# Residual added by TensorE in PSUM, and the right half of ff2 in two quarter banks for all chunks

## The chip, the cores and the metric

One Trainium2 chip, all 8 cores of it, four on each of its two dies. Every core runs the same program on its own 128 rows of the sequence and reads the whole set of weights. The time is the device time in microseconds of the slowest core. The profiled execution is one more run, in which a trace of every core is kept; its span (first to last instruction) is a little shorter than its time.

## The reference

One block of a streaming encoder on x (1024 rows, D = 1024), all in fp32. Cut to what matters here:

```
xn = rmsnorm(x, norm_mix_g);  proj = xn @ w_in                    # 1024 x 2048: h, gate_b, gate_c, v
y  = concat(gate_b * causal_conv3(gate_c * h),  pooled(v))        # mixers
x  = x + y @ w_out
xn = rmsnorm(x, norm_mlp_g)
hid = square(relu(xn @ w_ff1))                                     # 1024 x 4096
x  = x + hid @ w_ff2                                               # 4096 x 1024
out = rmsnorm(x, norm_final_g)          # x * rsqrt(mean(x*x) + EPS) * g
```

## The kernel before

**Tiles.** A core holds its 128 rows as partitions. Weights stream from HBM in 79 pieces (`PIECES`) of one, two or four blocks of 128 rows by 512 columns, 176 blocks in all, into a ring of 32 blocks (`raw`). An fp32 product is made of three products of a reduced type (fp32r): ScalarE copies a landed piece, rounded, into `w_hi` (`split_hi`, L425), VectorE subtracts to get the rest, `w_lo` (`split_lo`, L542), and TensorE multiplies hi by hi, hi by lo and lo by hi (`products`, L802). A block of 512 columns so costs three wide products. `w_hi` and `w_lo` are rings of 20 blocks. The low split of a piece frees its place in `raw`, and SP then issues another transfer.

**Order.** v, h, c, b, out, then the MLP in eight chunks of 512 hidden columns. ff1 of chunk c makes a 128x512 tile; ScalarE does relu and square; TensorE transposes it (four fp32 transposes, L859); ScalarE and VectorE split it into `hidden(c, False)` and `hidden(c, True)`. ff2 of a chunk has a left half (n = 0, columns 0 to 511) and a right half (n = 1), of two pieces each. The order is ff1(1), ff2(0), ff1(2), ff2(1), ff1(3), ff2(2), ff1(4), ff2(3), ff1(5), ff1(6), ff1(7), ff2(4), ff2(5), ff2(6), ff2(7). ff1(4) is pieces 42 to 45, ff2(3) pieces 46 to 49 (48 and 49 its right half), ff1(5) begins with piece 50, ff1(7) ends with piece 61, and ff2(7) is pieces 74 to 78. Every engine's program is written out by hand in the order of the pieces; extra operations stand behind fixed pieces ("if n == ..."). Semaphores join the engines.

**The norm of the MLP is put off.** ff1 runs on x times the norm's gain without 1/rms. Because of the squared relu, the result of ff2 then needs a factor 1/mean(x²), `inv_mean[:, 2:3]`, made by VectorE behind piece 47 (L580, L585, L688). `meansq[:, 2:3]` is its inverse.

**ff2 in PSUM.** The left half of all chunks adds up in bank 1, the right half of chunks 0 to 5 in bank 3. The right half of chunks 6 and 7 is computed in products of 256 columns into two quarter banks, 0 and 2 (`quarter_pass`, L817), so that its first half is done earlier at the very end. The last piece comes as two half-width pieces (77 and 78).

**The end.** When chunk 5 is done, VectorE adds bank 3 to x (L608). At the end it adds bank 1 (L697) and then the quarters (L702), each times inv_mean. ScalarE squares the left half and quarter 0 with a running sum (L523), VectorE squares quarter 1 (L709). Small steps follow (L713, L717), the square root on ScalarE (L527) and three VectorE steps (L720 to L726) to `final_rstd`. `gain` is the final norm's gain spread over all partitions (made by VectorE at L681, behind piece 45). GpSimd multiplies the left half by the gain (L411), ScalarE scales it by final_rstd (L531) and issues its transfer; VectorE makes the two quarters (L730), and SP issues theirs (L363).

Other fp32 products, not split: the pool sums (L884, L886) and the pool maps (L895), 128 columns or 16 each. Each shows as two instructions in the trace, and a transpose as one.

## Time and profile before

| | us |
|---|---|
| median of 3 runs | 160.61 (160.60 to 161.53) |
| profiled execution | 160.67 |
| its span, slowest core (6) | 158.7 |
| spans of the eight cores | 158.0, 158.0, 157.5, 156.9, 157.9, 157.1, 158.7, 158.6 |
| TensorE matmul busy | 149.0 (94% of the span) |
| VectorE busy | 129.1 (81%) |
| ScalarE busy | 117.6 (74%) |
| GpSimd busy | 10.3 (6%) |
| chain that ended last | PE 86%, DMA 4%, DVE 3%, ACT 2% |
| DMA | 47.77 MB, 301 GB/s in the mean |

Every time of the trace is from this one profiled execution, so sums are made against 160.67 us and the span of 158.7. PE is TensorE's matmul, DVE VectorE, ACT ScalarE, POOL GpSimd, SP SyncE. The granted TensorE clock was 0.985 to 0.994 of full speed on all cores. Matmuls overlap, so the duration of one (0.39 us for 512 columns) is more than its distance to the next.

### The profile page before, as it was taken

To read this page: it belongs to the slowest core of one execution; us is meant where nothing else is said; L and a number is where in the kernel's file an instruction comes from. 1 tells how busy PE (TensorE), PEld (TensorE's weight loads), DVE (VectorE), ACT (ScalarE), POOL (GpSimd) and SP (SyncE) were. 2 spreads that over 40 slices of the span, in tenths; PEclk is the share of its full clock that TensorE was granted. 3 is DMA by queue.
4 is the path that set the end of the run, shared out by engine and by line. 5 is a ranking of instruction groups with operands and counts; after the bars stand their busy time and mean duration, and the time that the engine had idled before them with its cause. 6 is when DMAs were issued, how large, how long until landed. Compare 5 with 4: busy or idle time off the path is not lost.

```text
span 158.7 us, 2640 instructions; the slowest of 8 cores (156.9 to 158.7 us)
## 1 busy us (share of the span) xinstructions
PE 149.0 (94%) x710; PEld 122.0 (77%) x710; DVE 129.1 (81%) x154; ACT 117.6 (74%) x151; POOL 10.3 (6%) x26
## 2 busy tenths in 40 slices
PE   6999999999999999999999999999999999999920
PEld 6768887888888887888888888867888888887810
DVE  0677885957999899999976896989798899996961
ACT  3387574879896877889697787899588998855541
POOL 4472004000000000000000000000000000000030
PEclk9999999999999999999999999999999999999996
DMA  4999999999999999999999999999999999995003
GB/s 127 240 306 336 333 304 374 328 337 349 330 355 326 345 351 328 349 339 293 308 349 326 335 363 332 357 337 332 347 344 338 336 339 340 286 313 172 5 0 132
DMA packets 9661, 47.77 MB, mean 301 GB/s; under 512 B 1072, under 2 KB 1456, under 8 KB 5808
## 3 DMA queue, kind: packets, MB, share of 16 engines
q1 hardware_dynamic: 9504, 47.35, 89.7%
q10 hardware_dynamic: 144, 0.26, 0.4%
q8 instruction: 6, 0.10, 0.3%
q14 instruction: 7, 0.06, 0.2%
HBM read 47.09 MB, written 0.52 MB: 300 GB/s over the span
## 4 chain that ended last, share of the span: by engine, by line
PE 86%; DMA 4%; DVE 3%; ACT 2%; issue 1%; SPq 1%; DVEq 0%; ACTq 0%
PE bank L802 70%; DMA raw<-weights 4%; PE bank L817 3%; PE bank L853 3%; PE bank L850 3%; PE bank L859 3%; DVE w_lo L542 2%; ACT w_hi L425 1%; PE bank L886 1%; PE bank L895 1%; PE bank L884 1%; PE bank L915 1%; PE bank L933 1%; PE bank L904 0%; ACT mixer L523 0%
## 5 line engine op out<-in xcount | busy, mean ns | idle before, releaser
L542 DVE TENSOR_TENSOR w_lo<-raw,w_hi 128x1024 fp32r<-128x1024 f32 (+2 forms) x79 | 104.4, 1351 | 17.2 <-ACT w_hi L425 16.2
L425 ACT ACTIVATE w_hi<-raw 128x1024 fp32r<-128x1024 f32 (+2 forms) x79 | 88.7, 1151 | 24.1 <-DMA raw<-weights 18.9
L802 PE MATMUL bank<-w_lo,xt_hi 128*128 128x512 f32 x104 | 31.9, 396 | 0.9 <-DVE w_lo L542 0.4
L802 PE MATMUL bank<-w_hi,xt_hi 128*128 128x512 f32 x104 | 32.5, 403 | 0.1
L802 PE MATMUL bank<-w_hi,xt_lo 128*128 128x512 f32 x104 | 31.3, 391 | 0.0
L802 PEld LDWEIGHTS bank<-w_lo,xt_hi 128*128 128x128 f32 x104 | 19.1, 188 | 6.8 <-issue 3.1
L802 PEld LDWEIGHTS bank<-w_hi,xt_lo 128*128 128x128 f32 x104 | 19.5, 188 | 4.3
L802 PEld LDWEIGHTS bank<-w_hi,xt_hi 128*128 128x128 f32 x104 | 18.5, 189 | 3.9 <-issue 0.7
L802 PE MATMUL bank<-w_lo,left_hi 128*128 128x512 f32 x64 | 19.5, 394 | 0.3 <-DVE w_lo L542 0.3
L802 PE MATMUL bank<-w_hi,left_hi 128*128 128x512 f32 x64 | 19.3, 394 | 0.0
L802 PE MATMUL bank<-w_hi,left_lo 128*128 128x512 f32 x64 | 19.2, 392 | 0.0
L802 PEld LDWEIGHTS bank<-w_lo,left_hi 128*128 128x128 f32 x64 | 11.7, 188 | 3.3 <-issue 0.9
L802 PEld LDWEIGHTS bank<-w_hi,left_lo 128*128 128x128 f32 x64 | 11.9, 188 | 2.5
L802 PEld LDWEIGHTS bank<-w_hi,left_hi 128*128 128x128 f32 x64 | 11.8, 188 | 2.5 <-issue 0.2
L411 POOL TENSOR_TENSOR mixer<-x_rows,mixer 128x512 f32<-128x512 f32 x1 | 1.3, 1276 | 125.0 <-DVE x_rows L697 125.0
L850 PE MATMUL bank<-w_hi,halo_t 128*128 128x512 f32 x24 | 7.4, 390 | 0.0
L853 PE MATMUL bank<-w_lo,halo_t 128*128 128x512 f32 x24 | 7.4, 390 | 0.0
L507 ACT ACTIVATE mixer<-bank 128x512 f32<-128x512 f32 x8 | 4.7, 589 | 2.1 <-PE bank L802 2.1
L865 PE MATMUL bank<-ones 128*128 128x128 f32 x20 | 4.6, 428 | 1.5 <-DVE ones L587 1.5
L510 ACT ACTIVATE hid<-mixer 128x512 f32<-128x512 f32 x8 | 5.0, 631 | 0.5
L865 PEld LDWEIGHTS bank<-ones 128*128 128x128 f32 x20 | 4.3, 331 | 1.4 <-issue 1.4
L853 PEld LDWEIGHTS bank<-w_lo,halo_t 128*128 128x128 f32 x24 | 4.5, 188 | 0.9
(105 smaller groups left out, 104.5 us busy)
## 6 DMA issues: line engine op xcount, KB each, us to landing
raw<-weights SPq DMA_DIRECT2D x30, 1024.0 KB, 20.4
raw<-weights SPq DMA_DIRECT2D x25, 512.0 KB, 15.7
raw<-weights SPq DMA_DIRECT2D x5, 256.0 KB, 7.4
raw<-head SPq DMA_DIRECT2D x1, 480.0 KB, 3.9
pool_map_head_sb<-pool_map_head SPq DMA_DIRECT2D x1, 320.0 KB, 15.6
raw<-x_t_rest SPq DMA_DIRECT2D x1, 256.0 KB, 7.3
out<-mixer SPq DMA_DIRECT2D x2, 128.0 KB, 2.4
out<-mixer ACTq DMA_DIRECT2D x1, 256.0 KB, 2.5
```

What stands on the lines that cost most here:

```text
L425: nc.scalar.activation(w_hi[:, in_split(n)], raw[:, in_raw(n, n + 1)], ACT.Copy).then_inc(w_hi_ready, 1)
L507: nc.scalar.activation(relu[c % 2], psum[BANK_FF1[c % 2]][:, :], ACT.Relu).then_inc(relu_ready, 1)
L510: nc.scalar.activation(hid[:, c % 2, :], relu[c % 2], ACT.Square).then_inc(hid_ready, 1)
L542: nc.vector.tensor_tensor(w_lo[:, in_split(n)], raw[:, in_raw(n, n + 1)], w_hi[:, in_split(n)].bitcast(F32), ALU.subtract).then_inc(w_lo_r ...
L802: done = nc.tensor.matmul(target(p), stationary, moving, start=first and i == 0, stop=last and i == 3 * p.nk - 1)
L817: done = nc.tensor.matmul(psum[BANK_LAST[q]][:, 0:QUARTER], block_of(p, kk)[activations == "lo"], (w_lo if weights == "lo" else w_hi)[:, a ...
L850: nc.tensor.matmul(psum[BANK_HALO[p.kind]][:, :], halo_t[:, p.k0 + kk, :], w_hi[:, split_block(n, kk)], start=first and kk == 0, stop=False)
L853: done = nc.tensor.matmul(psum[BANK_HALO[p.kind]][:, :], halo_t[:, p.k0 + kk, :], w_lo[:, split_block(n, kk)], start=False, stop=last and ...
L859: last = nc.tensor.transpose(psum[bank][:, j * T:(j + 1) * T], src[:, j * P:(j + 1) * P], ident[:, :])
L865: nc.tensor.matmul(psum[BANK_WARM][:, 0:P], ones[:, :], ones[:, :], start=True, stop=True)
L884: nc.tensor.matmul(psum[BANK_U][:, at], v_sb[:, at], bands[:, at], start=g == 0, stop=False)
L886: last = nc.tensor.matmul(psum[BANK_U][:, g * T:g * T + HALO], v_halo[:, g * P:(g + 1) * P], halo_bands[:, g * HALO:(g + 1) * HALO], start ...
```

## The change

- ff2's right half goes to the two quarter banks for all chunks; bank 3 is no longer used for ff2. Chunks 0 to 5 now run through `quarters_of` as chunk 6 did.
- Behind L688 VectorE makes `unnormed`, the identity times meansq[:, 2:3] (128x128, in `bands`, whose first use is over), and multiplies `gain` (128x1024) by inv_mean in place.
- TensorE adds the residual into the ff2 banks: `unnormed` as the stationary operand, x as the moving one, plain fp32, one product of 512 columns and two of 256, behind piece 49. The banks then hold ff2 + x * meansq, that is the new x divided by inv_mean. VectorE's four adds go.
- ScalarE squares all three parts straight from PSUM, scaled by inv_mean. VectorE makes the left half and quarter 0 times the new gain straight from PSUM (GpSimd's product goes); quarter 1 is made from PSUM with final_rstd at the end, quarter 0 then needs one more factor.
- The last products are put in another order: quarter 0 is finished before the last piece's products for quarter 1. The two output quarters are sent in the other order.

```diff
-BANK_FF2 = (1, 3)
-BANK_LAST = (0, 2)
+BANK_FF2 = 1
+BANK_QUARTER = (0, 2)
+        unnormed = bands[:, 0:T]
@@ sync
-            for i, at in enumerate(QUARTERS):
+            for i, at in enumerate(QUARTERS[::-1]):
@@ gpsimd
-            pool.wait_ge(gain_ready, 1)
-            pool.wait_ge(added, 1)
-            nc.gpsimd.tensor_tensor(result[:, wide(0)], x[:, wide(0)], gain[:, wide(0)], ALU.mult).then_inc(gained, 1)
@@ scalar
-            for i, at in enumerate((wide(0), QUARTERS[0])):
-                act.wait_ge(added, i + 1)
-                act.wait_ge(squared, 3 + i)
-                nc.scalar.activation(squares[:, at], x[:, at], ACT.Square,
-                                     accum_out=sumsq[:, 4 + i:5 + i]).then_inc(squared, 1)
+            act.wait_ge(inv_mean_ready, 2)
+            act.wait_ge(squared, 3)
+            act.wait_ge(piece_done, FF2_END[CHUNKS - 1][0] + 1)
+            nc.scalar.activation(squares[:, wide(0)], psum[BANK_FF2][:, :], ACT.Square,
+                                 scale=inv_mean[:, 2:3], accum_out=sumsq[:, 4:5]).then_inc(squared, 1)
+            for i, at in enumerate(QUARTERS):
+                act.wait_ge(quarter_done, i + 1)
+                act.wait_ge(squared, 4)
+                nc.scalar.activation(squares[:, at], psum[BANK_QUARTER[i]][:, 0:QUARTER], ACT.Square,
+                                     scale=inv_mean[:, 2:3], accum_out=sumsq[:, 5 + i:6 + i]).then_inc(squared, 1)
+            act.wait_ge(squared, 6)
             act.wait_ge(part_mean_ready, 2)
-            act.wait_ge(last_squared, 1)
@@ vector, in the loop over the pieces
-                if n == FF2_END[CHUNKS - 3][1] + 2:
-                    dve.wait_ge(inv_mean_ready, 2)
-                    dve.wait_ge(piece_done, FF2_END[CHUNKS - 3][1] + 1)
-                    nc.vector.scalar_tensor_tensor(x[:, wide(1)], psum[BANK_FF2[1]][:, :], inv_mean[:, 2:3],
-                                                   x[:, wide(1)], ALU.mult, ALU.add).then_inc(all_but_last_added, 1)
                     nc.vector.reciprocal(inv_mean[:, 2:3], meansq[:, 2:3]).then_inc(inv_mean_ready, 1)
+                    dve.wait_ge(ident_ready, 1)
+                    nc.vector.tensor_scalar_mul(unnormed, ident[:, :], meansq[:, 2:3]).then_inc(unnormed_ready, 1)
+                    dve.wait_ge(gain_ready, 1)
+                    dve.wait_ge(inv_mean_ready, 2)
+                    nc.vector.tensor_scalar_mul(gain, gain, inv_mean[:, 2:3]).then_inc(gain_scaled, 1)
@@ vector, at the end
-            dve.wait_ge(piece_done, FF2_END[CHUNKS - 1][0] + 1)
-            nc.vector.scalar_tensor_tensor(x[:, wide(0)], psum[BANK_FF2[0]][:, :], inv_mean[:, 2:3],
-                                           x[:, wide(0)], ALU.mult, ALU.add).then_inc(added, 1)
-            dve.wait_ge(all_but_last_added, 1)
-            for i, at in enumerate(QUARTERS):
-                dve.wait_ge(quarter_done, i + 1)
-                nc.vector.scalar_tensor_tensor(x[:, at], psum[BANK_LAST[i]][:, 0:QUARTER], inv_mean[:, 2:3],
-                                               x[:, at], ALU.mult, ALU.add).then_inc(added, 1)
-            dve.wait_ge(added, 3)
-            nc.vector.scalar_tensor_tensor(squares[:, QUARTERS[1]], x[:, QUARTERS[1]], 1.0, x[:, QUARTERS[1]], ALU.mult, ALU.mult,
-                                           accum_out=sumsq[:, 6:7]).then_inc(last_squared, 1)
+            dve.wait_ge(gain_scaled, 1)
+            nc.vector.tensor_tensor(result[:, wide(0)], psum[BANK_FF2][:, :], gain[:, wide(0)], ALU.mult).then_inc(gained, 1)
+            nc.vector.tensor_tensor(result[:, QUARTERS[0]], psum[BANK_QUARTER[0]][:, 0:QUARTER], gain[:, QUARTERS[0]],
+                                    ALU.mult).then_inc(gained, 1)
-            dve.wait_ge(gain_ready, 1)
-            for at in QUARTERS:
-                nc.vector.scalar_tensor_tensor(result[:, at], x[:, at], final_rstd[:, :], gain[:, at],
-                                               ALU.mult, ALU.mult).then_inc(scaled, 1)
+            nc.vector.scalar_tensor_tensor(result[:, QUARTERS[1]], psum[BANK_QUARTER[1]][:, 0:QUARTER], final_rstd[:, :],
+                                           gain[:, QUARTERS[1]], ALU.mult, ALU.mult).then_inc(scaled, 1)
+            dve.wait_ge(gained, 2)
+            nc.vector.tensor_scalar_mul(result[:, QUARTERS[0]], result[:, QUARTERS[0]], final_rstd[:, :]).then_inc(scaled, 1)
@@ tensor
+            def add_residual():
+                pe.wait_ge(unnormed_ready, 1)
+                nc.tensor.matmul(psum[BANK_FF2][:, :], unnormed, x[:, wide(0)], start=False, stop=False)
+                for q, at in enumerate(QUARTERS):
+                    nc.tensor.matmul(psum[BANK_QUARTER[q]][:, 0:QUARTER], unnormed, x[:, at], start=False, stop=False)
@@ last_products
                 for step in ("hi hi", "lo hi"):
                     quarter_pass(first, 0, step)
-                for q in range(len(QUARTERS)):
-                    quarter_pass(whole, q, "hi lo")
+                quarter_pass(whole, 0, "hi lo")
+                quarter_pass(first, 0, "hi lo").then_inc(quarter_done, 1)
                 for step in ("hi hi", "lo hi"):
                     quarter_pass(second, 1, step)
-                quarter_pass(first, 0, "hi lo").then_inc(quarter_done, 1)
+                quarter_pass(whole, 1, "hi lo")
                 quarter_pass(second, 1, "hi lo").then_inc(quarter_done, 1)
@@ the loop over the pieces
-                elif p.kind == "ff2" and p.c == CHUNKS - 2 and p.n == 1:
-                    quarters_of(n).then_inc(piece_done, 1)
+                elif p.kind == "ff2" and p.n == 1:
+                    quarters_of(n).then_inc(piece_done, 1)
+                    if n == FF2_END[3][1]:
+                        add_residual()
```

## Rows read from the trace of the kernel before

**Rows 1.** View of the cores: span and mean granted TensorE clock.
```profile
core 4: 157.9 us, clock 0.986
...
core 6: 158.7 us, clock 0.992
core 7: 158.6 us, clock 0.989
```
**Rows 2.** Chain that ended last, core 6: start us, length us, what.
```profile
38.24 0.89 PE bank L895 x8
...
98.04 0.44 PE bank L859 x4
...
110.09 0.44 PE bank L859 x4
...
141.99 2.87 PE bank L817 x24
...
148.77 2.64 PE bank L817 x22
```
**Rows 3.** The same chain on core 7.
```profile
99.57 10.92 PE bank L802 x48
...
142.39 0.95 PE bank L817 x8
...
148.80 2.65 PE bank L817 x22
```
**Rows 4.** The same chain on core 2.
```profile
142.39 2.87 PE bank L817 x24
...
148.01 2.65 PE bank L817 x22
```
**Rows 5.** Timeline of TensorE, core 4: start us, length us, engine, line, operation.
```profile
142.38 0.64 PE L817 MATMUL bank<-w_hi,xt_hi 128*128 128x256 f32 x4
...
148.40 0.63 PE L817 MATMUL bank<-w_hi,xt_hi 128*128 128x256 f32 x4
```
**Rows 6.** Groups of VectorE by form, core 6: busy us, mean ns, idle before.
```profile
L542 DVE TENSOR_TENSOR w_lo<-raw,w_hi 128x1024 fp32r<-128x1024 f32 x61 | 72.6, 1223 | 13.7 <-ACT w_hi L425 12.8 <-PE bank L802 0.7
...
L590 DVE TENSOR_SCALAR xt_hi<-raw 128x128 fp32r<-128x128 f32 x2 | 0.7, 397 | 3.8 <-DMA raw<-head 3.8
```
**Rows 7.** Timeline of core 6 around the reciprocal of L688.
```profile
101.46 1.24 DVE L681 STREAM_TRANSPOSE mixer<-raw 128x1024 f32<-128x1024 f32 x1
...
106.65 5.76 DVE L542 TENSOR_TENSOR w_lo<-raw,w_hi 128x1024 fp32r<-128x1024 f32 x5
...
108.03 0.70 PE L802 MATMUL bank<-w_lo,left_hi 128*128 128x512 f32 x2
```
**Rows 8.** Timelines of VectorE and TensorE, core 4, same place.
```profile
107.25 4.63 DVE L542 TENSOR_TENSOR w_lo<-raw,w_hi 128x1024 fp32r<-128x1024 f32 x4
...
108.65 0.68 PE L802 MATMUL bank<-w_lo,left_hi 128*128 128x512 f32 x2
```
**Rows 9.** Timelines of VectorE and TensorE, core 7, same place.
```profile
106.47 4.63 DVE L542 TENSOR_TENSOR w_lo<-raw,w_hi 128x1024 fp32r<-128x1024 f32 x4
...
108.51 0.61 PE L802 MATMUL bank<-w_lo,left_hi 128*128 128x512 f32 x2
```
**Rows 10.** Timeline of core 6 from the last products to the root.
```profile
151.11 0.52 PE L817 MATMUL bank<-w_lo,xt_hi 128*128 128x256 f32 x3
...
151.51 0.88 DVE L702 SCALAR_TENSOR_TENSOR x_rows<-bank,inv_mean,x_rows 128x256 f32<-128x256 f32 x2 [0.47 <-PE bank L817]
...
152.14 0.42 ACT L523 ACTIVATE mixer<-x_rows 128x256 f32<-128x256 f32 x1 [0.23 <-DVE x_rows L702]
...
152.46 0.19 ACT L523 ACTIVATION_READ_ACCUMULATOR mixer<-x_rows 128x1 f32 x1
...
153.15 0.29 ACT L527 ACTIVATE root<-sumsq,part_mean 128x1 f32<-128x1 f32 x1 [0.50 <-DVE part_mean L713]
```
**Rows 11.** Waits of core 6: us in all, times, longest us.
```profile
ACT mixer L507 <- PE bank L802: 2.1, 2, 1.7
```

More of the change, by code:

```diff
@@ L257, in build @@
         hid_transposed, hid_hi_ready, hid_lo_ready = sem("hid_transposed"), sem("hid_hi_ready"), sem("hid_lo_ready")
-        quarter_done, all_but_last_added = sem("quarter_done"), sem("all_but_last_added")
-        last_squared = sem("last_squared")
-        added, gained, scaled, scaled_first = sem("added"), sem("gained"), sem("scaled"), sem("scaled_first")
+        quarter_done, unnormed_ready, gain_scaled = sem("quarter_done"), sem("unnormed_ready"), sem("gain_scaled")
+        gained, scaled, scaled_first = sem("gained"), sem("scaled"), sem("scaled_first")
         final_rstd_ready = sem("final_rstd_ready")
@@ L748, in target @@
                     return psum[BANK_FF1[p.c % 2]][:, :]
-                return psum[(BANK_OUT if p.kind == "out" else BANK_FF2)[p.n]][:, :]
+                return psum[BANK_OUT[p.n] if p.kind == "out" else BANK_FF2][:, :]
             def first_last(p):
@@ L755, in first_last @@
                 if p.kind == "ff2":
-                    return p.c == 0 and p.k0 == 0, p.c == CHUNKS - 1 - 2 * p.n and p.k0 + p.nk == JB
+                    return p.c == 0 and p.k0 == 0, p.c == CHUNKS - 1 and p.k0 + p.nk == JB
                 return p.k0 == 0, p.k0 + p.nk == KB
@@ L816, in quarter_pass @@
                     at = split_block(n, 0, kk * QUARTER, QUARTER) if p.quarter is not None else split_block(n, kk, q * QUARTER, QUARTER)
-                    done = nc.tensor.matmul(psum[BANK_LAST[q]][:, 0:QUARTER], block_of(p, kk)[activations == "lo"],
+                    done = nc.tensor.matmul(psum[BANK_QUARTER[q]][:, 0:QUARTER], block_of(p, kk)[activations == "lo"],
                                             (w_lo if weights == "lo" else w_hi)[:, at],
-                                            start=p.c == CHUNKS - 2 and p.k0 == 0 and kk == 0 and step == "hi hi",
+                                            start=p.c == 0 and p.k0 == 0 and kk == 0 and step == "hi hi",
                                             stop=p.quarter == q and kk == blocks - 1 and step == "hi lo")
                 return done
+            def add_residual():
[3 more added lines that the diff above has]
+                    nc.tensor.matmul(psum[BANK_QUARTER[q]][:, 0:QUARTER], unnormed, x[:, at], start=False, stop=False)
             def quarters_of(n):
```

2 lines of the change are left out of this document (1 added, 1 removed).

## The prediction, made before the changed kernel was run

> **What bounds the kernel now.** The page came first: the chain that ended last lies almost wholly on TensorE. A modelled busy share can hide waits, so I read the spans of the cores [rows 1] and then the chains of single cores, piece by piece. On core 7, 48 products of 512 columns follow each other in 10.92 us, 0.2275 us each, with no hole [rows 3]. The same stretch on core 6, from one group of four transposes to the next, takes 110.09 − 98.04 = 12.05 us, where 0.44 + 10.92 = 11.36 would do: 0.69 us of waiting for split weights around 106 us [rows 2, 3].
>
> The second place to look at is the end of the stream. From the start of ff2's right half of chunk 6 to the last 24 quarter products lie 24 quarter products and 12 wide ones. On core 2 that distance is 148.01 − 142.39 = 5.62 us, all of it work [rows 4]. On core 6 it is 148.77 − 141.99 = 6.78, on core 7 148.80 − 142.39 = 6.41, on core 4 148.40 − 142.38 = 6.02 [rows 2, 3, 5]. So TensorE waits there 1.16, 0.79 and 0.40 us for weights that have only just landed, and on core 2 not at all. The kernel is bound by TensorE's own work; the slower cores carry up to 1.16 us (core 6 with the 0.69 above 1.85 us) of waits in which more TensorE work would cost nothing. The metric is the slowest core: 6 and 7 end within 0.1 us of each other, core 4 0.8 us earlier [rows 1].
>
> Third is the tail: from the last product to the end hardly anything overlaps, so a step there counts in full on every core.
>
> **Half of ff2 in quarter banks.** For chunks 0 to 5 the right half's 12 wide products become 24 quarter ones (chunks 6 and 7 have them already). 24 quarter products take 2.87 us [rows 2], 12 wide ones 10.92 / 4 = 2.73 [rows 3]: +0.14 us a chunk, 0.84 us for six. Three of these (0.42) come before the wait at 106 us, one (chunk 3) around it, two after it. It is TensorE work in a row; only a wait can hide it.
>
> **The residual as a product.** One product of 512 columns and two of 256, both operands plain fp32, between ff2 of chunk 3 and ff1 of chunk 5. The trace has no fp32 product that wide. Its fp32 products of 128 columns appear as two instructions each: the four pool maps (L895) are 8 instructions in 0.89 us, 0.111 each [rows 2]. If columns set this, 1024 columns are 8 × 2 = 16 such instructions, 1.78 us. If each instruction's weight load sets it, and columns cost what they do in the other products, it is 2 × (0.2275 + 2 × 0.12) = 0.93 us. I take 1.78, since L895 is the only one of these rows whose products have this operand type, and keep 0.93 as the lower end; no row speaks for more than 1.78. TensorE's new wait for `unnormed` has nothing late behind it: that tile is there at some 107.5 us, and TensorE comes to it after 110. The Trainium skill (FP8 and Floating Point Precision, TensorE Precision Notes) says that true fp32 takes four passes through the array; by it and the prices above the residual would be 4 × (0.2275 + 2 × 0.12) = 1.87 us, and the sum 0.1 us more. It is the rule that speaks against this change, and it speaks for the upper end.
>
> **VectorE's two new operations.** They stand behind the reciprocal of L688 and ahead of the low split of piece 48. Queued behind them are the low splits from 48 on; TensorE waits for split 48 with the third pass of chunk 3's right half. A tensor_scalar of 128x128 took 0.40 us (L590), the nearest row for `unnormed` [rows 6]. For scaling the gain, 128x1024 from SBUF to SBUF, the rows give 0.40 (same form, an eighth of the columns) and 1.24 (L681, same tile and size, another operation) [rows 6, 7]. Neither is nearer, so I take the middle, 0.82. Operations in a row start 0.10 us before the one ahead has ended (five splits of 1.22 in 5.76 us [rows 6, 7]). Delay of split 48: 0.40 + 0.82 − 0.20 = 1.02 us; ends 0.60 and 1.44. The Trainium skill (VectorE: DVE Perf Modes, The perf-mode tier table) gives fp32 tensor_scalar within SBUF its doubled rate, 1227 ns for 2048 columns; by it 1024 are some 0.69 us, an estimate, and the delay 0.89. No row of before shows it; the sum would fall by 0.13.
>
> Who has cover for that? On core 6 split 48 ended at 106.65 + 1.22 = 107.87 and its product began at 108.03 [rows 7]; on core 4 at 108.47 and 108.65 [rows 8]. These two have none. On core 7 it ended at 107.69 and the product began at 108.51 [rows 9]: less a hand-over of 0.16 that is 0.66 us of room, and the quarter products ahead add 0.42 + 0.05, so 1.13, just enough for 1.02.
>
> **Edits that cost nothing.** VectorE's early add of the right half (in chunk 7's time) goes from a queue that waits for landings there anyway. GpSimd's gain product lay beside the square root's chain. The last low splits have to be ready earlier, because the new order ends quarter 0 after 16 of the 24 products; TensorE comes there 2 us later than now, which covers it. SP sends quarter 1 ahead of quarter 0: the same two transfers, in the order in which they are now made. VectorE's later splits free the ring of landed weights later, but its transfers are issued many microseconds before they are needed.
>
> **The tail.** Now: the last three products start at 151.11, 151.23 and 151.35, and each takes 0.28, so the last ends at 151.63. VectorE has quarter 0 first (151.51) and quarter 1 behind it, squares that, and the square root begins at 153.15 [rows 10]: 1.80 us after the last product's start. New: ScalarE squares quarter 1 straight from PSUM. It starts 0.28 + 0.12 after the last product's start (the hand-over that quarter 0 has now: 151.11 + 0.28 to 151.51), its sum is read 0.32 + 0.19 = 0.51 later (152.14 to 152.65), and a hand-over of some 0.2 leads to the root: 1.11 us. Gain 0.69, say 0.70 us. Quarter 0 ends 8 products, 0.96 us, earlier, so its square and VectorE's two gain products fit in front. From the root on both kernels do the same steps. Bounds: 0.80 if the hand-over within ScalarE costs half; nothing, if the sums read from PSUM take as much longer as they save.
>
> **The sum, core by core.** Core 6: the 0.42 before 106 us vanishes in the 0.69 wait; the product behind split 48 is 1.02 late; + 0.09 for the rest of that chunk's quarters, + 1.78, + 0.28; less the 1.16 at the end: + 2.01. With the tail 158.7 + 2.01 − 0.70 = 160.0. Core 4: the same 3.17 less 0.40: 157.9 + 2.77 − 0.70 = 160.0. Core 7: 0.84 + 1.78 − 0.79 = 1.83: 158.6 + 1.83 − 0.70 = 159.7. The slowest is at 160.0, 1.3 us over 158.7. The profiled execution took 160.67 us with that span, 0.06 above the median of the three runs (160.61). Forecast: 160.67 + 1.3 = 162.0 us, 0.9% more.
>
> **Rivals.** *Slower: VectorE's insertion at full price.* At 1.24 us for the gain, cores 4 and 6 are 0.42 later: 162.4. It then also matters that ScalarE, which makes the high splits, waits for TensorE before ff1's relus. It did so twice already, 1.7 us at the longest [rows 11]; with TensorE 3 us later it waits longer, and the high splits behind come in a bunch. I price this at 0.4 us, a third of a split: 162.8; with the tail's gain halved 163.2. Place: splits 48 to 53 and 64 to 70. It decides (over 1% slower, 162.2) once the gain's scaling takes more than about 1 us. For it: cores 4 and 6 have no room at split 48. Against: behind it TensorE takes 6 × 0.2275 = 1.36 us a piece and VectorE 1.13, so the delay is made up. The skill's rate above speaks against it too.
>
> *A cheap residual.* If the fp32 products take 0.93 us, all cores are 0.85 earlier: 161.1. For it: nothing in the rows separates weight load from columns. Against: L895's two instructions a product.
>
> *The added work is hidden.* If landings set the end on every core, only the tail's gain is left: 160.67 − 0.70 = 160.0. For it: the waits on cores 4, 6, 7. Against: core 6 waits 1.85 us in all and is given 0.42 + 3.17, and core 2 has no wait at the end [rows 4].
>
> **Chances.** Forecast (161.5 to 162.3) 0.50; insertion at full price (up to 163.2) 0.32; cheap residual (160.9 to 161.5) 0.10; hidden 0.05; above 163.2 0.03. A measurement here tells a change from none at about 1%, so 159.0 to 162.2 is the same. Faster by over 1% needs more than the tail can give: 0.01. Same: 0.43 of the forecast's 0.50, the cheap residual and most of hidden, 0.57. Slower: 0.42. Range 161.0 to 163.2: the forecast, the slower rival and most of the cheap one.
>
> **What the changed profile would show.** The residual's products: six instructions, 1.7 to 1.8 us in all (0.9 for the cheap rival). Quarter products 0.12 us apart in chunks 0 to 5. `unnormed` at 0.35 to 0.40 and the gain at 0.7 to 0.9 us; low split 48 ends at some 109 us on the cores without room, its product right behind it. No wait of TensorE in the last 36 products of the slow cores. The root 1.1 us after the last product's start. The cores' spans closer together than now, near 160. The forecast is wrong if the landings themselves move, or if the waits lie on other cores in another run.

## The result, and the profile after

The changed kernel takes 161.89 us in the median of seven runs (161.56 to 162.03); the kernel before, on the same chip, 160.61 (160.55 to 161.53, seven runs). The ratio is 1.008, with a 95% interval of 1.0055 to 1.0106: 0.9 to 1.7 us slower. That is clear of no change, and in its middle less than the 1% that the prediction took for the least that can be told. In some executions the cores of one die show a lower granted clock and take longer; here and below the ratios and the means of the spans leave those out, while the medians are of all. The profiled execution took 161.68 us, its slowest cores 160.1. Before it was 160.67 and 158.7 [rows 1].

The view of the cores, of the changed kernel (span, mean granted clock of TensorE):
```profile
core 2: 159.7 us, clock 0.994
...
core 4: 159.3 us, clock 0.996
...
core 6: 160.1 us, clock 0.991
core 7: 160.1 us, clock 0.989
```
The clock is as before (0.989 to 0.996), so the time is not from there. The spread over the eight cores is 1.5 us (158.6 to 160.1), where it was 1.8.

The chain that ended last, core 6 (start, length, what):
```profile
109.31 2.15 PE bank L811 x16
111.46 0.86 PE bank L820 x2
112.32 0.86 PE bank L822 x4
113.19 0.44 PE bank L860 x4
...
139.91 2.87 PE bank L811 x24
142.78 2.75 PE bank L796 x12
145.53 2.87 PE bank L811 x24
148.40 2.75 PE bank L796 x12
151.15 2.88 PE bank L811 x24
```
L820 and L822 are the residual's products: two instructions in 0.86 us for 512 columns, four in 0.86 for twice 256, 1.72 us in all. At the end, from chunk 6's right half to the last 24 quarter products lie 151.15 − 145.53 = 5.62 us. That is the length of the work alone, as core 2 had it before [rows 4]; core 6 had 6.78 [rows 2]. Its 1.16 us of waiting for weights are gone, and core 7 (5.62 too) has lost its 0.79. The same two rows that bound the stretch before the end, the transposes at 113.19 and the right half of chunk 6 at 145.53, are 32.34 us apart; before they were 141.99 − 110.09 = 31.90 [rows 2]. Ahead of 109.31 this chain does not lie on TensorE: it goes over VectorE's scaling of the gain (from 107.28) and split 48 (from 107.95), and further back over one transfer of weights (80.49 to 101.01).

The same chain on core 7, around the new products:
```profile
100.39 8.20 PE bank L796 x36
108.58 2.87 PE bank L811 x24
111.46 0.86 PE bank L820 x2
112.32 0.86 PE bank L822 x4
```
36 wide products at 0.228 us, then 24 quarter ones in 2.87, with no hole: this core had room for VectorE's two new operations, called its insertion from here on. Core 6 had none, as its timelines of VectorE and TensorE show (an entry in brackets is the idle time before an instruction, and what ended it):
```profile
106.98 0.16 DVE L685 RECIPROCAL inv_mean<-meansq 128x1 f32<-128x1 f32 x1
107.08 0.29 DVE L687 TENSOR_SCALAR bands_sb<-ident,meansq 128x128 f32<-128x128 f32 x1
107.28 0.75 DVE L690 TENSOR_SCALAR mixer<-mixer,inv_mean 128x1024 f32<-128x1024 f32 x1
107.95 5.76 DVE L544 TENSOR_TENSOR w_lo<-raw,w_hi 128x1024 fp32r<-128x1024 f32 x5
...
108.09 0.63 PE L811 MATMUL bank<-w_hi,left_lo 128*128 128x256 f32 x4
109.31 0.71 PE L811 MATMUL bank<-w_lo,left_hi 128*128 128x256 f32 x4 [0.59 <-DVE w_lo L544]
```
From the reciprocal to split 48 there are 107.95 − 106.98 = 0.97 us, where the reciprocal alone took 0.17 (split 48 began at 106.65 on this core before [rows 7]). The split is 0.80 later, and TensorE, which would have gone on at 108.09 + 0.48 = 108.57, goes on at 109.31: 0.74 us of waiting. Core 1 waits 0.52 us there, the other six less than 0.1.

The tail, timeline of core 6 (TensorE's last product is the fourth of those at 153.38 and starts at 153.74; L529 is the square root):
```profile
153.21 0.47 ACT L525 ACTIVATE mixer<-bank,inv_mean 128x256 f32<-128x256 f32 x1 [1.19 <-PE bank L811]
...
153.38 0.64 PE L811 MATMUL bank<-w_lo,xt_hi 128*128 128x256 f32 x4
...
154.17 0.47 ACT L525 ACTIVATE mixer<-bank,inv_mean 128x256 f32<-128x256 f32 x1 [0.39 <-PE bank L811]
154.54 0.19 ACT L525 ACTIVATION_READ_ACCUMULATOR mixer<-bank,inv_mean 128x1 f32 x1
...
154.88 0.29 ACT L529 ACTIVATE root<-sumsq,part_mean 128x1 f32<-128x1 f32 x1
```
The root begins 1.14 us after the last product's start, where [rows 10] had 1.80; on all eight cores it is 1.14 or 1.15 now and was 1.79 or 1.80. From the root to the end it is 5.08 us in the mean of the cores, 5.22 before. So the tail gives back 0.65 + 0.14 = 0.79 us in the mean. The stream ahead of it has grown by more: the last product starts at 153.74 on core 6 (151.35 before [rows 10]), and in the mean of the eight cores at 153.27 instead of 150.84, 2.43 us later. 2.43 − 0.79 = 1.64 is what the mean span has grown by; the slowest core's has grown by 1.4.

### The profile page after: what moved, and what is told of

It reads as the page before. It is cut to its first block, busy times and chain, and to the rows that moved or that the text cites. A ratio compares the mean times of both kernels' runs of the same rounds, so it can differ in the third digit from the quotient of the medians.

```text
span 160.1 us, 2842 instructions; the slowest of 8 cores (158.6 to 160.1 us)
## 1 busy us (share of the span) xinstructions
PE 151.4 (95%) x788; PEld 127.5 (80%) x788; DVE 127.8 (80%) x152; ACT 117.6 (73%) x153; POOL 9.1 (6%) x25
## 4 chain that ended last, share of the span: by engine, by line
PE 70%; DMA 17%; DVE 3%; issue 3%; ACT 3%; DVEq 1%; SPq 1%; ACTq 0%
PE bank L796 47%; DMA raw<-weights 17%; PE bank L811 10%; PE bank L851 3%; PE bank L854 3%; DVE w_lo L544 2%; PE bank L860 2%; ACT w_hi L422 1%; PE bank L887 1%; ACT mixer L499 1%; PE bank L896 1%; PE bank L885 1%; PE bank L916 1%; PE bank L934 1%; PE bank L822 1%
## 5 line engine op out<-in xcount | busy, mean ns | idle before, releaser
L422 ACT ACTIVATE w_hi<-raw 128x1024 fp32r<-128x1024 f32 (+2 forms) x79 | 87.8, 1150 | 19.1 <-DMA raw<-weights 16.7
L796 PE MATMUL bank<-w_lo,left_hi 128*128 128x512 f32 x40 | 12.1, 396 | 0.0
L796 PE MATMUL bank<-w_hi,left_hi 128*128 128x512 f32 x40 | 11.9, 394 | 0.0
L796 PE MATMUL bank<-w_hi,left_lo 128*128 128x512 f32 x40 | 11.8, 393 | 0.0
L796 PEld LDWEIGHTS bank<-w_lo,left_hi 128*128 128x128 f32 x40 | 7.2, 188 | 2.0 <-issue 0.6
L796 PEld LDWEIGHTS bank<-w_hi,left_lo 128*128 128x128 f32 x40 | 7.4, 188 | 1.6
L796 PEld LDWEIGHTS bank<-w_hi,left_hi 128*128 128x128 f32 x40 | 7.3, 188 | 1.4
L811 PE MATMUL bank<-w_lo,left_hi 128*128 128x256 f32 x48 | 7.8, 285 | 0.6 <-DVE w_lo L544 0.6
L811 PE MATMUL bank<-w_hi,left_lo 128*128 128x256 f32 x48 | 7.7, 283 | 0.0
L811 PE MATMUL bank<-w_hi,left_hi 128*128 128x256 f32 x48 | 7.7, 282 | 0.0
L811 PEld LDWEIGHTS bank<-w_hi,left_hi 128*128 128x128 f32 x48 | 7.0, 190 | 0.5
L811 PEld LDWEIGHTS bank<-w_lo,left_hi 128*128 128x128 f32 x48 | 6.6, 191 | 0.8 <-issue 0.8
```

Source lines behind the costliest of these rows:

```text
L422: nc.scalar.activation(w_hi[:, in_split(n)], raw[:, in_raw(n, n + 1)], ACT.Copy).then_inc(w_hi_ready, 1)
L796: done = nc.tensor.matmul(target(p), stationary, moving, start=first and i == 0, stop=last and i == 3 * p.nk - 1)
L811: done = nc.tensor.matmul(psum[BANK_QUARTER[q]][:, 0:QUARTER], block_of(p, kk)[activations == "lo"], (w_lo if weights == "lo" else w_hi)[: ...
```

## The experiments

Twelve runs of nine kernels, four at a time on one chip, each set with its own executions of the kernel before. The mean of the eight cores' spans is given beside the time; it scatters less than the slowest core. With ± is twice its standard error.

| | us, median | ratio to before (95%) | mean of the eight spans |
|---|---|---|---|
| set 1: before | 168.88 | | 165.70 ± 0.10 |
| again (the change itself) | 169.74 | 1.0041 (1.0018 to 1.0064) | 167.09 ± 0.16 |
| no_residual | 168.36 | 0.9955 (0.9926 to 0.9985) | 165.46 ± 0.29 |
| wide_right | 169.70 | 1.0047 (1.0024 to 1.0070) | 166.69 ± 0.18 |
| gain_later | 169.42 | 1.0019 (0.9997 to 1.0041) | 166.99 ± 0.17 |
| set 2: before | 163.07 | | 159.57 ± 0.11 |
| tail_only | 162.22 | 0.9931 (0.9900 to 0.9962) | 158.88 ± 0.17 |
| last_quarter_only | 162.75 | 0.9989 (0.9959 to 1.0020) | 159.61 ± 0.22 |
| old_last_order | 163.58 | 1.0028 (1.0003 to 1.0053) | 160.79 ± 0.08 |
| wide_right_again | 163.85 | 1.0041 (1.0008 to 1.0073) | 160.46 ± 0.18 |
| set 3: before | 160.55 | | 157.82 ± 0.08 |
| again_2 (the change itself) | 162.07 | 1.0100 (1.0055 to 1.0145) | 159.70 ± 0.19 |
| gain_later_2 | 161.66 | 1.0058 (1.0034 to 1.0083) | 159.39 ± 0.10 |
| wide_gain_later | 160.79 | 1.0006 (0.9980 to 1.0032) | 158.49 ± 0.10 |
| last_quarter_b | 160.50 | 0.9994 (0.9967 to 1.0021) | 157.78 ± 0.09 |

### Set 1: the whole change, and three parts of it undone

**again** is the changed kernel once more, as the partner of the other three.

> The changed kernel itself, once more, as the yardstick for the kernels run beside it. Expected 161.9 us, 0.8% over before, as measured first; a ratio outside 1.004 to 1.012 would mean that chips or sessions differ by more than the parts that are looked for.

**no_residual** leaves out the three residual products and nothing else.
```diff
-                    if n == FF2_END[3][1]:
-                        add_residual()
```


> The changed kernel without TensorE's three residual products (the residual x is left out of the result; all else stays, VectorE's two operations too). Theory (TensorE's own work sets the end on every core): the products took 0.86 + 0.86 = 1.72 us in the trace, and all of it comes back: 160.2 us, between 160.1 and 160.5, a bit less than all where landings become the limit again. Rival (the work fell into waits for landings and the loss came from elsewhere): under 0.9 us comes back, 161.0 or more.

**wide_right** computes the right half of chunks 0 to 5 in wide products again, into bank 3 (whose sum is dropped).
```diff
-                    quarters_of(n).then_inc(piece_done, 1)
+                    (quarters_of(n) if p.c == CHUNKS - 2 else products(n)).then_inc(piece_done, 1)
```


> The changed kernel with ff2's right half of chunks 0 to 5 in wide products into bank 3, as before the change (that bank's sum is left out of the result; the residual products stay). Theory: 72 wide products instead of 144 quarter ones save 6 x 0.14 = 0.84 us of TensorE, all of it on the path: 161.05 us (160.9 to 161.3). Rival (a quarter product costs nothing beyond its columns, or hides in waits): 161.7 to 161.9.

**gain_later** moves the scaling of the gain from behind piece 47 to behind chunk 5.
```diff
                 split_lo(n)
+                if n == FF2_END[CHUNKS - 3][1] + 2:
+                    dve.wait_ge(gain_ready, 1)
+                    dve.wait_ge(inv_mean_ready, 2)
+                    nc.vector.tensor_scalar_mul(gain, gain, inv_mean[:, 2:3]).then_inc(gain_scaled, 1)
```


> The changed kernel with the scaling of the gain moved from behind piece 47 to behind low split 71 (where VectorE's early add was before). Theory (the insertion costs 0.8 us, but only on a core whose low split 48 has no room, core 6 in the first profile, and cores 2 and 7 end as late without it): the slowest core gains little, 161.6 to 161.9 us; in the profile no wait of TensorE over 0.3 us at piece 48 on any core. Rival (the insertion sets the time of the slowest core): 0.5 to 0.8 us less, 161.1 to 161.4.

All kernels of this set, the one before too, ran at a lower granted clock, and so some 8 us longer. The windows of core 2 of again (the column after the brackets is the granted clock, as a share of 2.4 GHz and a mean of the stretch):
```profile
60.00:80.00 20.00, 20.00 (x100) 17.02 (x99) 19.09 (x22) 16.14 (x21) 0.00 (x0) 0.89 1.00 328
80.00:100.00 20.00, 20.00 (x95) 17.18 (x94) 15.14 (x15) 13.97 (x18) 0.00 (x0) 0.86 1.00 335
...
140.00:160.00 20.00, 20.00 (x129) 18.18 (x129) 17.44 (x17) 14.91 (x19) 0.00 (x0) 0.98 0.35 104
```
TensorE was busy for all 20 us of each of these windows, so here the clock was lower without a pause of TensorE's before it. Its chain shows it in the lengths:
```profile
92.23 9.45 PE bank L796 x36
...
105.09 8.71 PE bank L796 x36
113.80 3.20 PE bank L811 x24
117.00 1.05 PE bank L820 x2
118.05 1.05 PE bank L822 x4
```
The residual takes 2.10 us instead of 1.72, 24 quarter products 3.20 instead of 2.87. Everything of TensorE's is stretched and nothing of VectorE's (a low split of 128x1024 takes 1.22 us as before), so VectorE is ahead: no core waits for split 48 in the profile of again, and gain_later has nothing to take away (−0.10 in the mean of the spans, inside the scatter). no_residual saves 1.63 us in the mean of the spans, 0.86% at the slowest core: most of the residual's 2.0 us (2.10 on six cores of again, 1.72 on cores 6 and 7) lie on the path of every core, and waits of the kind seen in [rows 2] do not hide them. wide_right saves 0.40 ± 0.24 in the mean and nothing in the time, where 0.84 had been counted. The rows above show why less was to be had. From 92.3 to 101.6 us the granted clock was 0.81, and the 36 wide products there took 9.45 us, 3.15 for twelve; from 113.8 to 117.0 it was 0.81 too, and the 24 quarter ones took 3.20. At that clock the quarter form costs 0.05 us a chunk, not 0.13. (It is one of the two values between which the clock of core 2 went to and fro in that execution from 48 to 142 us; the other is 1.00.) The set so settles the residual, and leaves the price at full clock of the quarter banks and of the insertion to the next.

### Set 2: the tail by itself

**tail_only** keeps the new tail alone: no residual products (so the output lacks x), wide products for chunks 0 to 5, no `unnormed`, the gain scaled behind chunk 5.

> The changed kernel without its added TensorE work and without the insertion at piece 47: no residual products (the residual is left out of the result), no unnormed, the right half of chunks 0 to 5 in wide products into bank 3 (left out of the result too), the gain scaled behind low split 71. What is left of the change is the new tail and the order of the last products. Theory: TensorE's work is that of before, so only the tail's 0.7 to 1.0 us shows (root 0.66 us earlier after the last product's start in the first trace): 159.6 to 159.9 us where before takes 160.6, ratio 0.994 to 0.996. Where the granted clock is low (before at 168.9 us) the tail is as long in microseconds: ratio about 0.996. Rival (the tail gained nothing by itself; the cores' ends moved with landings): ratio within 0.002 of 1.

**last_quarter_only** starts from the kernel before. It keeps bank 3 and VectorE's adds, GpSimd's product too, but gives quarter 1 its residual by TensorE (one product of 256 columns behind chunk 6), scales only that quarter of the gain, and lets ScalarE square it from PSUM.
```diff
+                    if n == FF2_END[CHUNKS - 2][1]:
+                        pe.wait_ge(unnormed_ready, 1)
+                        pe.wait_ge(all_but_last_added, 1)
+                        nc.tensor.matmul(psum[BANK_LAST[1]][:, 0:QUARTER], unnormed, x[:, QUARTERS[1]], start=False, stop=False)
@@ scalar, behind the squares of the left half and of quarter 0
+            nc.scalar.activation(squares[:, QUARTERS[1]], psum[BANK_LAST[1]][:, 0:QUARTER], ACT.Square,
+                                 scale=inv_mean[:, 2:3], accum_out=sumsq[:, 6:7]).then_inc(squared, 1)
```


> A version that keeps the new tail at a fraction of its price, built on the kernel before: right half of chunks 0 to 5 wide in bank 3 and added early by VectorE, left half and quarter 0 added by VectorE as before; only quarter 1, the one part on the path, gets its residual from TensorE, as one fp32 product of 256 columns (0.43 us) behind piece 73; quarter 1 squared and scaled straight from PSUM; last products in the new order; unnormed and 256 columns of the gain scaled behind low split 53. Theory (price is TensorE's columns, gain is the tail): + 0.43 - 0.7 to 0.8, and on cores that wait for landings near the end the 0.43 is hidden too: 160.0 to 160.4 us, ratio 0.996 to 0.999. Rival (the gain needs all parts in PSUM, since ScalarE now starts on SBUF sums that VectorE makes later): ratio 1.000 to 1.003.

**old_last_order** is the changed kernel with the last products in the order of before.
```diff
-                quarter_pass(whole, 0, "hi lo")
-                quarter_pass(first, 0, "hi lo").then_inc(quarter_done, 1)
+                for q in range(len(QUARTERS)):
+                    quarter_pass(whole, q, "hi lo")
                 for step in ("hi hi", "lo hi"):
                     quarter_pass(second, 1, step)
-                quarter_pass(whole, 1, "hi lo")
+                quarter_pass(first, 0, "hi lo").then_inc(quarter_done, 1)
                 quarter_pass(second, 1, "hi lo").then_inc(quarter_done, 1)
```


> The changed kernel with the last products in the order of before: quarter 0 ends only two products ahead of quarter 1. Theory: ScalarE squares both quarters, 0.5 us each, so the second starts after the first instead of at its own product: root later by 0.2 to 0.4 us, 162.1 to 162.3 us, ratio 0.002 above the changed kernel's. Rival (order plays no part): the changed kernel's ratio.

**wide_right_again** repeats wide_right.

> The kernel of wide_right once more. There, at a granted clock of about 0.92, it came out at the changed kernel's own ratio (1.0047 against 1.0041), 0.84 us against the expectation. Theory A (at full clock 144 quarter products cost 0.84 us over 72 wide ones, but where the clock is held down the throttle gives the gaps between short products back): at full clock 161.05 us, ratio 1.003; at a low one again 1.004 to 1.005. Theory B (the quarter products never cost anything end to end): the changed kernel's ratio at full clock too, 1.008.

tail_only is faster than before: 0.69 us in the mean of the spans, 1.1 by the ratio. Its root comes 1.14 us after the last product's start on every core. So the tail's gain is real, and the rest of the change eats it. Its profile also shows how the waits at the end depend on the work ahead: with TensorE's work as before, from chunk 6's right half to the last 24 products are 5.84 to 6.94 us on the eight cores, while it is 5.62 on all eight in old_last_order and wide_right_again, which have the residual's products.

old_last_order needs 1.36 us to the root on all eight cores, 0.21 more than the changed kernel. ScalarE's timeline on core 6 shows why:
```profile
155.82 0.47 ACT L525 ACTIVATE mixer<-bank,inv_mean 128x256 f32<-128x256 f32 x1 [1.91 <-PE bank L811]
...
156.28 0.46 ACT L525 ACTIVATE mixer<-bank,inv_mean 128x256 f32<-128x256 f32 x1
...
156.99 0.29 ACT L529 ACTIVATE root<-sumsq,part_mean 128x1 f32<-128x1 f32 x1
```
Quarter 1's square stands behind quarter 0's and starts without an idle entry, because ScalarE is still busy; in the changed kernel it has 0.39 us of idle time before it. A third of the tail's 0.65 us is the order of the products, two thirds are the shorter steps.

last_quarter_only keeps the time of before (0.9989), where 0.996 to 0.999 had been expected. Its root came 1.38 to 1.96 us after the last product's start: on core 3, for instance, the left half's add had to wait for the last low splits (it began at 151.66), and ScalarE then took three squares one after another (152.55, 153.37, 153.97) to a root at 154.68, 1.96 after the product at 152.72.

wide_right_again came out no better than the changed kernel did elsewhere (1.0041). The nearest partner in its set is old_last_order: of the 0.33 us between their means of the spans 0.21 are the order of the last products, so the wide form saved 0.12 ± 0.2. On six of its eight cores TensorE waited 1.1 to 2.5 us around pieces 46 to 48. Core 1, timeline of TensorE:
```profile
105.75 0.71 PE L797 MATMUL bank<-w_hi,left_hi 128*128 128x512 f32 x2 [0.54 <-ACT left_hi L515]
...
108.10 0.69 PE L797 MATMUL bank<-w_lo,left_hi 128*128 128x512 f32 x2 [0.27 <-DVE w_lo L545]
...
110.80 0.69 PE L797 MATMUL bank<-w_lo,left_hi 128*128 128x512 f32 x2 [0.62 <-DVE w_lo L545]
```
VectorE's insertion runs from 108.57 on this core, so only the last of these waits stands behind it; counted from the distances of the products it is 0.85 us, and 0.35 to 0.88 on the eight cores (0.77 in the mean). The waits ahead of it, 0.58 us in the mean and 1.6 on core 2, cannot come from it: there ScalarE had waited 2.2 us for weights to land between 98 and 105 us. So two causes share the loss. With wide products ahead, TensorE comes to split 48 earlier and meets the insertion there, and in this set the weights landed late besides. To price the quarter banks, the insertion has to be out of the way first. That gave the last set its form.

### Set 3: the insertion out of the way, then the quarter banks

**again_2** is the changed kernel, **gain_later_2** is gain_later, each once more.

> The changed kernel as the yardstick of this set. Expected at full clock 0.8% over before; with the granted clock near 0.92 0.4% over, as in the first set.

> The gain scaled behind low split 71 instead of piece 47, once more, since in the first set no core waited at piece 48 at all (granted clock 0.92), so the move had nothing to remove there. Theory: on cores with a wait for split 48 it goes (0.7 us on core 6 of the first trace), which takes 0.1 to 0.5 us off the slowest core and 0.1 to 0.2 us off the mean of the cores' spans. Rival (the wait is only put off to the next late landing): no difference from the changed kernel.

**wide_gain_later** has both edits, gain_later's and wide_right's. Against gain_later_2 it differs by the width of 72 products alone.

> Right half of chunks 0 to 5 wide again in bank 3 (left out of the result) and the gain scaled behind split 71. wide_right alone came out beside the changed kernel in one set, and in the other its profile had waits of 1.1 to 2.1 us at pieces 46 to 48 on six of eight cores. Theory (TensorE that arrives 0.4 us earlier at split 48 only waits longer behind VectorE's insertion, so one of the two savings is eaten): with both out the full 0.84 us and the insertion's part show, ratio 0.005 to 0.007 below the changed kernel's of this set. Rival (it is the landings themselves that are late there, not the insertion): still waits around pieces 46 to 48, and not over 0.003 below.

**last_quarter_b** is last_quarter_only with quarter 0's square on VectorE, so that ScalarE has two squares in the tail and not three.
```diff
-            for i, at in enumerate((wide(0), QUARTERS[0])):
+            for i, at in enumerate((wide(0),)):
@@ vector, behind the add of quarter 0
+            nc.vector.scalar_tensor_tensor(squares[:, QUARTERS[0]], x[:, QUARTERS[0]], 1.0, x[:, QUARTERS[0]], ALU.mult, ALU.mult,
+                                           accum_out=sumsq[:, 5:6]).then_inc(quarter_squared, 1)
```


> last_quarter_only mended: there ScalarE squared left half, quarter 0 and quarter 1 one after the other, the first only after VectorE's add behind its last low split, so the root came 1.4 to 1.96 us after the last product's start, against 1.15 in the changed kernel. Now VectorE squares quarter 0 itself. Theory: root at 1.15 to 1.4 us, and TensorE's price is the 0.43 us of one product: ratio 0.995 to 0.998 against before, faster than both kernels. Rival (the left half's add still ends too late on cores that wait for landings): 0.999 or more.

This set ran at the clock of the first result, and the change costs about what it did there: 1.010. In again_2 core 3 waits for split 48, by 0.24 us and what the queue around it adds (from 108.92 to 109.80 are 0.88 us, where four quarter products take 0.48):
```profile
107.77 0.75 DVE L690 TENSOR_SCALAR mixer<-mixer,inv_mean 128x1024 f32<-128x1024 f32 x1
...
108.92 0.64 PE L811 MATMUL bank<-w_hi,left_lo 128*128 128x256 f32 x4
109.80 0.71 PE L811 MATMUL bank<-w_lo,left_hi 128*128 128x256 f32 x4 [0.24 <-DVE w_lo L544]
```
In gain_later_2 the same core has the split right behind `unnormed`, and TensorE does not wait:
```profile
106.01 0.29 DVE L691 TENSOR_SCALAR bands_sb<-ident,meansq 128x128 f32<-128x128 f32 x1
...
106.21 4.62 DVE L544 TENSOR_TENSOR w_lo<-raw,w_hi 128x1024 fp32r<-128x1024 f32 x4
...
108.75 0.64 PE L812 MATMUL bank<-w_hi,left_lo 128*128 128x256 f32 x4
109.23 0.64 PE L812 MATMUL bank<-w_lo,left_hi 128*128 128x256 f32 x4
```
Seven of the eight cores have no wait there. It saves 0.31 us in the mean of the spans and 0.4 at the slowest core. The slowest core of its profiled execution, 1, still waits 1.3 us, nearly all of it ahead of split 48 (for `left_hi`, which ScalarE made late after 1.6 us of waiting for a landing). Such waits are one reason why the 0.74 of core 6 does not come back whole.

The scaling's old place also costs something far behind it. From the transposes at some 112 us to chunk 6's right half are 32.30 to 32.36 us on every core of the changed kernel, of again_2 and of old_last_order, and 32.18 to 32.22 on every core of gain_later_2. The 0.12 us are a wait for a low split at some 137 us. How two operations at 107 us come to delay it was not found.

wide_gain_later against gain_later_2 is 0.90 us shorter in the mean of the spans, 0.87 in the time: the 0.84 of the six chunks, now that little stands in the way (in its profile cores 3 and 7 wait 0.3 and 0.5 us around split 48, the others not at all). With the rows of set 1 at a granted clock of 0.81 this bears out theory A of wide_right_again. Its chain on core 3:
```profile
99.84 11.28 PE bank L798 x48
111.12 0.86 PE bank L822 x2
111.97 0.86 PE bank L824 x4
...
144.69 2.87 PE bank L813 x24
...
150.31 2.88 PE bank L813 x24
```
Even here the end is 5.62 us of work without a wait. What remains against the kernel before is the residual's 1.72, less some 0.8 of the tail, less the end's waits: +0.67 in the mean of the spans, and at the slowest core, where the waits were longest, nothing (1.0006).

last_quarter_b takes as long as the kernel before (0.9994), where 0.995 to 0.998 had been expected: 0.43 us of fp32 product in place of 1.72, no quarter banks for chunks 0 to 5, and still no gain, since its root came 1.14 (core 4) to 1.89 us (core 1) after the last product's start. The mean is 1.35, 0.44 less than the 1.79 of before, and that is just the price of the product. Of the kernels with the whole computation it is 1% ahead of the changed one and no faster than the one before. VectorE's and GpSimd's timeline of core 3 shows what held it up:
```profile
151.57 1.29 POOL L412 TENSOR_TENSOR mixer<-x_rows,mixer 128x512 f32<-128x512 f32 x1 [125.06 <-DVE x_rows L708]
...
152.25 0.88 DVE L716 SCALAR_TENSOR_TENSOR mixer<-x_rows 128x256 f32<-128x256 f32 x1
...
153.64 0.29 ACT L532 ACTIVATE root<-sumsq,part_mean 128x1 f32<-128x1 f32 x1 [0.42 <-DVE part_mean L723]
```
and of core 4:
```profile
149.41 1.29 POOL L412 TENSOR_TENSOR mixer<-x_rows,mixer 128x512 f32<-128x512 f32 x1 [123.27 <-DVE x_rows L708]
...
150.39 0.60 DVE L716 SCALAR_TENSOR_TENSOR mixer<-x_rows 128x256 f32<-128x256 f32 x1
```
The square of 256 columns took 0.88 and 0.60 us where 0.43 is its time alone (L709 of the kernel before, core 6); on core 1, whose root was the latest, it took 1.20. More on this at the end.

## Why the prediction held, and where it did not

**The bound.** TensorE's own work in a row, with waits that hide only a part: shown. Leaving out the 0.84 us of the quarter form (wide_gain_later) shortened the mean of the spans by 0.90, leaving out the residual (no_residual) by 1.63 of some 2.0.

**Residual, 1.78 counted: 1.72 measured.** The price follows the columns, as L895 [rows 2] had it: 512 columns cost 0.86 us, and 256 cost 0.43. The rival of the cheap residual (0.93) has fallen, by the rows of L820 and L822 and by no_residual's 1.63 us. The Trainium skill (FP8 and Floating Point Precision, TensorE Precision Notes) has true fp32 as four passes; the trace agrees: 0.86 us are four times 0.215, against 0.229 from one split product of 512 columns to the next. The 1.87 worked out with that rule was too much because this distance was taken for a pass.

**Quarter banks, 0.84 counted: 0.87 to 0.90 measured** at full clock. What of it comes before piece 48 can be hidden on a core that would otherwise wait for split 48.

**The insertion, a delay of 1.02 counted: 0.80 measured.** `unnormed` took 0.29 us, less than the 0.35 to 0.40 forecast, the gain's scaling 0.75 (0.82 counted). Here the step missed in its size: L590, from which 0.40 us was taken for `unnormed`, has the same shape but another output type (fp32r); whether that is the reason was not tested. The Trainium skill (VectorE: DVE Perf Modes, The perf-mode tier table) gives fp32 tensor_scalar its doubled rate, from which 0.69 had been estimated; 0.75 lies between that and the 0.82 counted. The rival at full price needed over 1 us for the gain and has fallen. Its second part, ScalarE's waits for TensorE ahead of the relus, did show: the waits of core 6 in the changed kernel have
```profile
ACT mixer L504 <- PE bank L796: 3.9, 4, 1.7
```
against 2.1 us and two waits before [rows 11]. Behind 110 us TensorE then waited on every core, but by 0.12 us only, for a low split at some 137 us (set 3 above), where the rival had priced 0.4. That this wait comes from ScalarE's is not shown.

**Which core has cover: missed.** Core 4 was to have none and had it; it ended at 159.3, not 160.0. Before the change it had waited 0.44 us around 106 us (its transposes at 98.73 and 110.53 are 11.80 us apart, where core 7 has 11.36), a wait that the sum for core 4 left out and that went with the change. The last 24 products of core 7 were to start 1.83 us later and started 2.33 later, those of core 6 2.01 and 2.38. Two terms failed. The first is the start: the transposes ahead of chunk 3's right half come 0.49 us later in the mean of the cores, where 0.42 was counted, but from 0.6 us earlier (core 1) to 1.0 later (core 5), and on cores 6 and 7 0.9 and 0.8 later. The second is core 6's wait of 0.69 us around 106. It went but for 0.17, so the 0.93 of the later start less these 0.52 left 0.4 us, where nothing had been counted. again_2 has its waits for split 48 on cores 2 and 3, again on none, so who has room there changes from one execution to the next.

**End waits.** Gone on every core, as forecast, but two cores had been overlooked. Before, from chunk 6's right half to the last 24 products were 6.28 us on core 0 and 6.09 on core 1, so these waited 0.66 and 0.48 us too; with the 1.16, 0.79 and 0.40 of cores 6, 7 and 4 that is 3.5 us on five cores, 0.44 in the mean. Core 2 had no wait to lose there and paid in full: its span was 157.5 us and is 159.7.

**The tail, 0.70 counted: 0.65 measured**, on all eight cores, plus 0.14 in the mean after the root, which had been counted at nothing (some 0.1 of it is quarter 0's last step, 0.35 us now and half of two in 0.88 before). On core 6 it was 0.31. The squares and gain products ahead did fit in front, as argued.

**The sum.** 160.67 + 1.3 = 162.0 stands against 161.89, and 160.0 for the slowest core against 160.1. That it came so near is in part luck: on core 6 the last product starts 2.39 us later, 0.38 more than counted, and from there to the end it takes 0.96 us less, 0.26 more than the 0.70 counted. The two misses nearly cancel, and inside the first one the insertion counted 0.22 too dear makes up for half of the late start.

In the mean of the cores the last product starts 2.43 us later, and the parts of it are these: 0.49 until chunk 3's transposes; 1.92 from there to the next (the residual's 1.72, one chunk's quarters 0.14, waits around split 48 0.20, less the waits of 0.69 and 0.44 us that cores 6 and 4 had there, 0.14); 0.45 from there to chunk 6's right half (two chunks' quarters 0.33, from gain_later_2 against wide_gain_later, and the 0.12 at 137 us); less the end waits, 0.44. The rival in which waits hide all added work (160.0) has fallen with it.

**Open.** At the lower clock of set 1 the whole change costs 0.41% only, with every TensorE product dearer, and undoing the quarter banks saves nothing at the slowest core. The kernel before is slowed by 8.3 us there and the changed one by 7.8. The quarter form explains a part: it costs 0.05 instead of 0.13 us a chunk where the granted clock is 0.81, less than 0.5 us over six chunks. Against that the residual is up to 0.38 dearer, so the rest is not settled; no run varied the clock alone. It wasn't tried either to put the tail's new steps on the kernel before without GpSimd's product.

## What to carry to other kernels

Work on a saturated engine is paid in full on every core, while what it takes off the tail is a few small steps: price both in the same row of terms, and give the expensive form (here fp32 products at four times the price per column, twice the number of products per chunk) only to the part that stands in the tail. Even so it may come out even: last_quarter_b did this and was 1% ahead of the changed kernel, but level with the one before. An operation inserted into the queue of an engine that feeds the saturated one costs its length less the cover at that place (and here 0.12 us more 30 us later), and the cover differs from core to core and from run to run, so put it where that engine waits for landings anyway: in gain_later_2 the gain's scaling ran 36 us later (at 143.5) and nothing waited for it. Read the mean of all cores' spans beside the slowest, and change one thing from a base in which no other wait takes up what is saved: wide_right and wide_gain_later made the same edit, and only the second showed its 0.87 us at full clock.

## What the runs showed of the hardware

**A split product has a fixed part, an fp32 one nearly none.** 12 wide split products take 2.75 us and 24 quarter ones 2.87: 0.229 and 0.1196 us each. The 256 columns between them cost 0.109, so some 0.011 us of each product do not depend on the columns; twelve more products a chunk are 0.13 of the 0.15 us a chunk that wide_gain_later saved. The fp32 products take 0.86 us for 512 columns and 0.43 for 256, with nothing left over. Where the granted clock was 0.81 (set 1) the fixed part nearly vanished: 0.2625 us for 512 columns and 0.1333 for 256, so 0.004 us that do not depend on the columns. What the 0.011 us are was not tested.

**VectorE waited for GpSimd's product to end.** In last_quarter_b, core 3, GpSimd's product ends at 151.57 + 1.29 = 152.86, and VectorE's square, begun at 152.25, ends at 153.13, 0.27 later. On core 4 the two ends are 150.70 and 150.99, 0.29 apart. So it is on all eight cores: begun 0.32 to 0.92 us ahead of it, the square takes 0.60 to 1.20 us and ends 0.28 us after GpSimd's product. In last_quarter_only a VectorE product of 256 columns did the same on the seven cores where the two overlap (on core 3, 153.81 and 154.10). As 0.28 is less than the 0.43 that the square takes alone, a part of it, or of the recorded end of GpSimd's, is not held. The quarter's add at 151.65 on core 3, which reads PSUM and only one wide tile in SBUF, was not: it ended at 152.14, in the middle of GpSimd's product, after 0.49 us as elsewhere. The Trainium skill (SBUF — State Buffer, SBUF: two separate sides) says that a VectorE operation with two SBUF inputs and a GpSimd operation that reads SBUF exclude each other for the whole instruction; the trace agrees. The changed kernel has no GpSimd product in its tail, so this wait is not in it.

**The same kernel took 160.6, 163.1 and 168.9 us** on different occasions, the last two on one chip. The 168.9 went with a granted clock of 0.92 in the mean of a core and 0.86 to 0.89 in its middle (stretches at 1.00 and at 0.81 in turn), while TensorE never paused. For 163.1 the clock was 0.98 to 0.99. There the weights landed later: in tail_only, whose TensorE work is that of the kernel before, all eight cores wait for weights at the end (0.2 to 1.3 us beyond the 5.62 of work), where five did in the first profile. Why they landed later is not known. Ratios within a set are safe from this, times across sets are not.
